# Scaling and shifting the key latents four blocks at a time in a hybrid decoder layer on eight cores

## The chip, the cores and the metric

The kernel runs on one Trainium2 chip, on all 8 of its cores, each with its own share of the rows and no traffic between them. The metric is the device time of one execution in microseconds (us), that of the slowest core; a kernel's time is the median of its runs. Engines are named as in the profile: PE is TensorE (PEld its weight loads), DVE is VectorE, ACT is ScalarE, POOL is GpSimd, SP is SyncE, which issues the loads.

## The reference, cut to what matters

One decoder layer on a sequence of 2048 rows of 1024 features, float32. The change touches the key/value latent, 256 columns of the input projection, and its RMS norm.

```python
h = rms_norm(x, g_pre) * (1.0 + scale) + shift          # rms_norm divides each row by its root mean square
proj = h @ w_in                                          # ... q latent | kv latent | rope key | gates ...
q = (rms_norm(q_lat, g_q) @ w_uq)
kv = (rms_norm(kv_lat, g_kv) @ w_ukv)                    # kv_lat: (2048, 256)
y_a = (a_b * causal_dwconv3(a_c * a_v) * silu(a_z)) @ w_conv_out
y_b = (causal_softmax_attention(q, kv, rope key) * silu(b_z)) @ w_mla_out
m = sigmoid(gate_a) * y_a + sigmoid(gate_b) * y_b
out = x + gate * rms_norm(m @ w_out, g_post)
```

## The kernel before

Each core makes its own 256 rows of the result (`OWN`), but the key latents of all 2048 rows, as 16 blocks of 128 rows (`SB`). Matrix products are made from float32 split in two parts: ACT copies a tile of weights to its high part (`w_hi`, line 844), DVE subtracts it from the tile for the low part (`w_lo`, line 751), and PE makes three passes, low by high and high by high (lines 1536, 1537) and high by low (line 1540). In the projections to 256 columns the two passes with `w_hi` go over all eight k first, and only then does PE wait for `w_lo` (`low_ready`); in the `q` units all three passes need both parts from the start.

The work is a list of units, `UNITS`, written out by `_plan`. Every engine walks the same list in the same order. At unit n ACT and DVE first prepare the weight tile of two units later (`AHEAD` = 2, in rings of `RING` = 3 tiles), then do what the unit itself asks, and then what `_behind` hangs behind it (`EXTRA`, done by each engine's `key_extra`).

The key latents come early, in the 16 `kv` units: a raw product of rows not yet divided by their root mean square. They lie in `lat`, 128 partitions x 16 blocks x 256. Once the row factor `r_tok` and the bias row `kv_bias` are known, "level" makes lat = lat * r_tok + kv_bias. It is one DVE operation (a `scalar_tensor_tensor`, line 1213) for each block, two blocks behind each of the eight `ya` units (the products `y @ w_conv_out`). Each adds 1 to the semaphore `lat_a`. Behind a `ya` unit j from 1 on (and behind the first `q` unit) ACT does "square", blocks 2j-2 and 2j-1: it waits for `lat_a` of the block, squares it into `junk_l` and sums the squares of a row (line 900). Later come "mean", "root" and "scale" on these sums, and then the transposes of the scaled latents.

So DVE's queue at a `ya` unit reads: `w_lo` of the tile two units on; `m_a` (line 1324), the unit's own product from PSUM by its gate; the level operations of two blocks. After `ya` 4 and 6 there is a `kt` unit, in which PE transposes four blocks of the rotated shared key `k_rope` (line 1656), which POOL makes (`key_turn`, lines 802 to 812, four groups of eight operations) while the `ya` units run; ACT copies the result (`kr_hi`) and DVE makes `kr_lo` (line 751). After the eighth `ya` unit come four `q` units (tiles of 768 columns, `uq`), with a `kt` unit behind the first and the third.

The end of DVE's part and the semaphores around "square":

```python
if what == "square":                    # ACT
    for b in range(first, end):
        act.wait_ge(lat_a, b + 1)
```

Of the kernel before, what the change touches and what calls it, by code (L numbers as in the profile page):

```python
# [19 lines left out]
P = 128  # L20
# [13 lines left out]
Q_LORA, KV_LORA = 384, 256  # L34
# [13 lines left out]
ALU = mybir.AluOpType  # L48
# [67 lines left out]
def _unit(kind, i, tile=None):  # L116
    if tile is not None and tile not in W_TILES:
        W_TILES.append(tile)
        TILES.append(tile)
    UNITS.append((kind, i, W_TILES.index(tile) if tile is not None else None))  # L120


def _behind(*work):
    EXTRA.setdefault(len(UNITS) - 1, []).append(work)


def _plan():
    for b in range(SB):
        _unit("kv", b, ("xt", b))
    w1 = 0  # L130
    for j in range(KQ):
        _unit("qlat", j, ("w1", w1))
        w1 += 1
    stat = 0
    for i in range(KD):
        for kind in "vcbz":
            _unit(kind, i, ("w1", w1))
            w1 += 1
            if (kind, i) == ("c", 1):
                _unit("qss", 0)  # L140
            if kind == "v":
                TILES.append(("gate", i))
            if kind == "z" or (kind == "b" and i % 2):
                TILES.append(("stat", stat))
                stat += 1
        if i == KD // 2:
            _unit("kvb", 0)
    for j in range(KD):
        _unit("ga", j, ("w1", w1 + j))
        if stat < SB:  # L150
            TILES.append(("stat", stat))
            stat += 1
        if j in (3, 4, 6, 7):
            _unit("qrt", (j % 3, j // 6))
        if j in (1, 2, 4, 5):
            _unit("qr", ((j - 1) % 3, j // 4), ("qr", j // 4))
    w1 += KD
    for j in range(KD):
        _unit("ya", j, ("w1", w1 + j))
        _behind("level", 2 * j, 2 * j + 2)  # L160
        if j in (4, 6):
            _unit("kt", (j // 2 - 2, KL))
        if j >= 1:
            _behind("square", 2 * j - 2, 2 * j)
    w1 += KD
    for pair in range(HEADS // 2):
        _unit("q", pair, ("uq", pair))
        if pair == 0:
            _behind("square", SB - 2, SB)
        if pair == 1:  # L170
            _behind("mean")
        if pair == 2:
            _behind("root")
        if pair == 3:
            _behind("scale", 0, 4)
        if pair in (0, 2):
            _unit("kt", (2 + pair // 2, KL))
    for j in range(KD):
        _unit("gb", j, ("w1", w1 + KD + j))
        if j in (0, 3, 6):  # L180
            _behind("high", j // 3)
        if j in (4, 7):
            _behind("low", j // 3 - 1)
        if j in (1, 2, 4, 5, 7):
            first = {1: 4, 2: 6, 4: 8, 5: 10, 7: 12}[j]
            _behind("scale", first, first + 2)
        if j in (2, 3, 5, 6):
            _unit("kt", ((j - 2) // 3, (j - 2) % 3))
    for j in range(KD):
        _unit("zz", j, ("w1", w1 + j))  # L190
        if j == 0:
            _behind("scale", 14, 16)
        if j == 2:
            _behind("high", 3)
            _behind("low", 2)
        if j == 5:
            _behind("low", 3)
        if j in (0, 1, 3, 4):
            _unit("kt", (2 + j // 3, j % 3))
    for first in (0, HEADS // 4):  # L200
        for a in range(KL):
            for pair in range(first, first + HEADS // 4):
                _unit("qt", (pair, a), ("uk", pair // 2))
    for half in range(2):
        _unit("gg", half)
# [139 lines left out]
def build(nc, xo, xtok, pos, cst, crow, gkv, invf, hmask, wada, xall, xt, w1, kvw, uq, qr, uk, uv, mo, wo, out):  # L345
    with ExitStack() as ctx:
        sem = lambda name: ctx.enter_context(nc.semaphore(name))
# [18 lines left out]
        r_tok = at("r_tok", 2.03125, [SB])  # L366
# [9 lines left out]
        kv_bias = at("kv_bias", 8.3125, [KVW])  # L376
# [66 lines left out]
        lat = at("lat", R + 48, [SB, KV_LORA])  # L443
# [42 lines left out]
        row_in = sem("row_in")  # L486
        kw_scaled = sem("kw_scaled")
        lat_a = sem("lat_a")
        rope_a = sem("rope_a")
        xo_in = sems("xo_in", 2)  # L490
        x_in = sems("x_in", FIRST)
# [577 lines left out]
        def _(dve):  # L1069
# [91 lines left out]
            for k in range(KD):  # L1161
                if k == KD - 1:
# [4 lines left out]
                                         in1=consts[:, C_GPRE + k:C_GPRE + k + 1], op0=ALU.add, op1=ALU.mult)\  # L1167
# [41 lines left out]
            def key_extra(what, first=0, end=0):  # L1209

                if what == "level":
                    for b in range(first, end):
                        dve.scalar_tensor_tensor(out=lat[:, b, :], in0=lat[:, b, :], scalar=r_tok[:, b:b + 1],  # L1213
                                                 in1=kv_bias[:, 0:KV_LORA], op0=ALU.mult, op1=ALU.add).then_inc(lat_a, 1)
                elif what == "mean":
                    dve.wait_ge(lat_sq, SB)
                    dve.tensor_scalar(kv_t[:, 0, :], kv_ss[:], 1.0 / KV_LORA, EPS, ALU.mult, ALU.add).then_inc(lt_step, 1)
                elif what == "root":
                    dve.wait_ge(lt_root, 1)
                    newton(kv_t[:, 2, :], kv_t[:, 1, :], kv_t[:, 0, :], lt_step, 1)  # L1220
                elif what == "low":
                    blocks = slice(4 * first, 4 * first + 4)
                    dve.wait_ge(kn_hi_r, first + 1)
                    dve.wait_ge(p_full, unit("kt", (first, KL - 1)) + 1)
                    subtract(dve, kn_lo[:, blocks, :], lat[:, blocks, :], kn_hi[:, blocks, :]).then_inc(kn_lo_r, 1)

            place = START
            for n, (kind, i, _) in enumerate(UNITS):
# [7 lines left out]
                if kind == "v":  # L1236
# [7 lines left out]
                    if i == 2:  # L1244
# [3 lines left out]
                        for k in range(KQ):  # L1248
                            dve.scalar_tensor_tensor(out=q_lat[:, k, :], in0=q_lat[:, k, :],
                                                     scalar=consts[:, C_GQ + k:C_GQ + k + 1], in1=q_sq[:, 0, :],  # L1250
                                                     op0=ALU.mult, op1=ALU.mult).then_inc(qn_f, 1)
# [8 lines left out]
                elif kind == "c":  # L1260
# [10 lines left out]
                    for tap in range(CONV_K):  # L1271
# [4 lines left out]
                        else:  # L1276
                            dve.wait_ge(cv_step, 3 * i + tap)
                            dve.scalar_tensor_tensor(out=cv, in0=u, scalar=w_tap, in1=cv, op0=ALU.mult,
                                                     op1=ALU.add).then_inc(cv_step, 1)
# [28 lines left out]
                elif kind == "ga" and i == 1:  # L1308
# [3 lines left out]
                                             op0=ALU.mult, op1=ALU.mult).then_inc(tab_sin, 1)  # L1312
# [27 lines left out]
                elif kind == "kv":  # L1340
                    if i in TAB_UNITS:
                        first = TAB_UNITS.index(i)
# [44 lines left out]
                elif kind == "qrt":  # L1387
                    tb, half = i
                    dve.wait_ge(u_act, ACT_UNITS[n])
                    rows = slice(ROPE, P)  # L1390
                    hi = turned_rows(tb, half)[rows]
                    free(subtract(dve, hi, bank(n).rearrange("p (b n) -> p b n", b=8)[rows], hi), n)
                elif kind == "qt":
# [3 lines left out]
                                                  scalar=k_gain[:, a:a + 1],  # L1397
                                                  in1=pair_rows(qt_hi, a, pair).bitcast(F32),
                                                  op0=ALU.mult, op1=ALU.subtract), n)
# [40 lines left out]
            for what, u, i in STEPS:  # L1440
# [16 lines left out]
                elif what == "out":  # L1457
                    k = TURNS[what, u, i]
                    dve.wait_ge(ol_hi_r, KL * i + KL)
                    for a in range(KL):  # L1460
                        ins = dve.scalar_tensor_tensor(out=out_columns(ol_lo, a, i), in0=turned_out(k, a), scalar=k_gain[:, a:a + 1],
                                                       in1=out_columns(ol_hi, a, i).bitcast(F32), op0=ALU.mult, op1=ALU.subtract)
# [40 lines left out]
            for tb in range(TB):  # L1503
# [3 lines left out]
                for p, q in enumerate(ROW_PIECES[tb]):  # L1507
                    _, first, width = PIECES[q]
# [3 lines left out]
                    else:  # L1512
                        dve.wait_ge(o_step, done + p)
                        dve.scalar_tensor_tensor(out=st(0), in0=o_ss[:, tb, p:p + 1], scalar=1.0 / D, in1=st(0), op0=ALU.mult,
                                                 op1=ALU.add).then_inc(o_step, 1)
# [11 lines left out]
                for f in range(2):  # L1527
                    half = slice(f * CH, (f + 1) * CH)
                    dve.scalar_tensor_tensor(out=o_fin[:, tb, half], in0=o_fin[:, tb, half], scalar=st(2),
                                             in1=x_own[:, tb, half], op0=ALU.mult, op1=ALU.add).then_inc(o_done, 1)  # L1530
# [405 lines left out]
```

## Time and profile before

| | |
|---|---|
| median of 3 runs | 508.21 us (508.02 to 508.49) |
| the profiled execution | 508.74 us |
| its span, slowest core (core 1) | 506.9 us (the 8 cores: 504.6 to 506.9) |
| PE busy | 483.9 us, 95% |
| DVE busy | 360.7 us, 71% |
| ACT busy | 282.7 us, 56% |
| POOL busy | 38.5 us, 8% |
| level operations (line 1213) | 16, at 226.7 to 248.8 us |

The profile is of one execution, on its slowest core. The execution's own time is 1.8 us longer than the span, for what lies around it. A timeline row gives start and duration in us, then engine, line, operation, what is written and read, the shape, and how often the row merges equal neighbours; idle time before it stands in brackets with what ended it. Instructions of one engine overlap a little in it: the next starts before the last one's end.

### The profile page before, as it was taken

The page shows a single profiled execution, that of the slowest core. Times are in us where ns is not written, and L with a number is a line of the kernel's source. Part 1 is how long each engine was busy: PE and PEld are TensorE (multiplying, and loading weights), DVE is VectorE, ACT ScalarE, POOL GpSimd, SP SyncE. Part 2 cuts the span into 40 slices and gives each one's busy share as a digit, 9 for nine tenths or more (in the row PEclk, how much of TensorE's full clock was granted, in tenths as well). Part 3 has the DMA queues.
Part 4 walks back from the last instruction along what each step waited for, and adds up shares of the span by engine and source line. Part 5 has one row for each costly group of instructions (what it writes and reads, how often), then busy time and mean ns, then how long its engine had stood idle before and what let it go on. Part 6 is the DMA issues. An engine that isn't in the chain of part 4 may idle for free.

```text
span 506.9 us, 9047 instructions; the slowest of 8 cores (504.6 to 506.9 us)
## 1 busy us (share of the span) xinstructions
PE 483.9 (95%) x3500; PEld 453.8 (90%) x3500; DVE 360.7 (71%) x676; ACT 282.7 (56%) x552; POOL 38.5 (8%) x52
## 2 busy tenths in 40 slices
PE   3799989999999999999899999899999999999995
PEld 1468989999999999999899999789898899899984
DVE  1466889989997876889967786566554454487675
ACT  3245377676755466557799757245433344554462
POOL 1000033000000000069600000000000000000000
PEclk9999999999999999999999999999999999999999
DMA  7999984799899999335597920000000000499702
GB/s 210 315 323 326 314 287 126 209 282 299 215 295 331 302 277 304 127 90 163 159 256 211 246 87 1 1 0 1 3 0 1 1 0 1 113 319 338 228 1 83
DMA packets 24370, 86.75 MB, mean 171 GB/s; under 512 B 2950, under 2 KB 3207, under 8 KB 23816
## 3 DMA queue, kind: packets, MB, share of 16 engines
q1 hardware_dynamic: 24328, 86.17, 56.2%
q8 instruction: 28, 0.46, 0.4%
q14 instruction: 14, 0.11, 0.1%
HBM read 83.02 MB, written 3.15 MB: 170 GB/s over the span
## 4 chain that ended last, share of the span: by engine, by line
PE 70%; DVE 12%; DMA 7%; ACT 4%; SPq 3%; issue 3%; DVEq 0%; ACTq 0%
PE psum L1536 20%; PE psum L1540 20%; PE psum L1537 19%; DVE w_lo L751 4%; DMA raw_b<-in_xt 4%; DMA raw<-in_xt 3%; PE psum L1731 3%; DVE ang L1205 2%; DVE lat L1213 2%; SPq L662 2%; PE psum L1715 2%; PE psum L1713 2%; ACT w_hi L844 1%; ACT f_hi L844 1%; PE psum L1656 1%
## 5 line engine op out<-in xcount | busy, mean ns | idle before, releaser
L1536 PE MATMUL psum<-h_lo,w_hi 128*128 128x256 f32 (+1 forms) x472 | 118.5, 288 | 0.0
L1537 PE MATMUL psum<-h_hi,w_hi 128*128 128x256 f32 (+1 forms) x472 | 117.2, 283 | 0.0
L751 DVE TENSOR_TENSOR w_lo<-raw,w_hi 128x1024 fp32r<-128x1024 f32 (+1 forms) x58 | 74.0, 1278 | 21.6 <-ACT w_hi L844 21.4
L1536 PEld LDWEIGHTS psum<-h_lo,w_hi 128*128 128x128 f32 x472 | 89.0, 189 | 0.1
L1537 PEld LDWEIGHTS psum<-h_hi,w_hi 128*128 128x128 f32 x472 | 88.8, 188 | 0.1
L1540 PE MATMUL psum<-h_hi,w_lo 128*128 128x256 f32 (+1 forms) x472 | 67.6, 285 | 0.8 <-DVE w_lo L751 0.8
L844 ACT ACTIVATE w_hi<-raw 128x1024 fp32r<-128x1024 f32 (+1 forms) x58 | 60.4, 1041 | 12.6 <-PE psum L1540 7.1
L1540 PEld LDWEIGHTS psum<-h_hi,w_lo 128*128 128x128 f32 x472 | 61.5, 188 | 1.0 <-DVE w_lo L751 1.0
L1025 ACT ACTIVATE pt_hi<-psum 128x512 fp32r<-128x512 f32 (+3 forms) x38 | 21.1, 556 | 52.5 <-PE psum L1731 52.5
L1409 DVE TENSOR_REDUCE row_max<-psum 128x1 f32<-128x512 f32 (+3 forms) x40 | 24.4, 611 | 32.9 <-PE psum L1715 20.6
L844 ACT ACTIVATE w_hi<-raw_b 128x1024 fp32r<-128x1024 f32 (+1 forms) x28 | 29.2, 1042 | 16.5 <-PE psum L1540 9.7
L1536 PE MATMUL psum<-kn_lo,pt_hi 128*128 128x256 f32 x136 | 36.9, 302 | 1.6 <-DVE o_n L1437 1.3
L751 DVE TENSOR_TENSOR w_lo<-raw_b,w_hi 128x1024 fp32r<-128x1024 f32 (+1 forms) x28 | 33.5, 1203 | 5.5 <-ACT w_hi L844 5.4
L1537 PE MATMUL psum<-kn_hi,pt_hi 128*128 128x256 f32 x136 | 34.2, 282 | 0.0
L1536 PE MATMUL psum<-kT_lo,qt_hi 128*128 128x512 f32 (+3 forms) x80 | 31.4, 393 | 0.1
L751 DVE TENSOR_TENSOR pt_lo<-psum,pt_hi 128x512 fp32r<-128x512 f32 (+3 forms) x38 | 24.1, 633 | 9.7 <-ACT pt_hi L1025 9.4
L1088 DVE SCALAR_TENSOR_TENSOR ada_raw<-ada_raw,c_row 128x1024 f32<-128x1024 f32 x16 | 19.4, 1223 | 14.7 <-DMA ada_raw<-in_wada 13.3
L1013 ACT ACTIVATE probs<-psum,neg_max 128x512 f32<-128x512 f32 (+3 forms) x40 | 24.8, 625 | 9.1 <-DVE neg_max L1420 9.1
L1537 PE MATMUL psum<-kT_hi,qt_hi 128*128 128x512 f32 (+3 forms) x80 | 29.2, 365 | 0.0
L1540 PE MATMUL psum<-kT_hi,qt_lo 128*128 128x512 f32 (+3 forms) x80 | 29.1, 364 | 0.0
L1536 PE MATMUL psum<-kw_lo,w_hi 128*128 128x320 f32 x88 | 26.3, 313 | 1.9 <-DVE h_f L1131 1.3
L1592 PE MATMUL psum<-kw_s,x_raw 128*128 128x320 f32 x80 | 25.1, 474 | 3.1 <-ACT kw_s L851 3.1
(281 smaller groups left out, 1106.5 us busy)
## 6 DMA issues: line engine op xcount, KB each, us to landing
raw<-in_w SPq DMA_DIRECT2D x45, 512.0 KB, 6.5
raw_b<-in_w SPq DMA_DIRECT2D x22, 512.0 KB, 7.1
ada_raw<-in_wada SPq DMA_DIRECT2D x16, 512.0 KB, 17.3
raw<-in_xall SPq DMA_DIRECT2D x10, 512.0 KB, 7.1
raw_f<-in_mo SPq DMA_DIRECT2D x8, 512.0 KB, 15.9
raw_f<-in_wo SPq DMA_DIRECT2D x8, 512.0 KB, 9.1
raw<-in_xt SPq DMA_DIRECT2D x7, 512.0 KB, 18.8
raw_b<-in_wada SPq DMA_DIRECT2D x6, 512.0 KB, 7.9
```

The lines of the kernel that those rows point to most:

```text
L662: sp.dma_start(ada_raw[i % ADA_RAW][:], wada[column]).then_inc(ada_in[i % ADA_RAW], 16)
L751: return eng.tensor_tensor(out_, x, hi.bitcast(F32), ALU.subtract)
L844: act.activation(w_split(j)[0][:, 0:tile_width(t)], x, ACT.Copy).then_inc(whi, 1)
L1013: act.activation(probs[:, u % 2, off:off + w], psum[:, s_bank, 0:w], ACT.Exp, bias=neg_max[:, b:b + 1], scale=SCALE, accum_out=row_sum[:, ...
L1025: act.activation(pt_hi[:, g % 3, 0:w], psum[:, 4 + k % 2, 0:w], ACT.Copy).then_inc(pt_hi_r, 1)
L1088: dve.scalar_tensor_tensor(out=x, in0=x, scalar=1.0, in1=c_row[:], op0=ALU.mult, op1=ALU.mult, accum_out=ada[:, column:column + 1])\
L1409: dve.tensor_reduce(row_max[:, b, c:c + 1], psum[:, s_bank, 0:w], AX.X, ALU.max).then_inc(mx_step, 1)
L1536: pe.matmul(out_, a[0], b[1], start=start, stop=False)
L1537: pe.matmul(out_, a[0], b[0], start=False, stop=False)
L1540: return pe.matmul(out_, a[1], b[0], start=False, stop=stop)
L1592: ins = pe.matmul(bank(n)[:, 0:KVW], x_raw[n][:, k * P:(k + 1) * P], kw_s[:, k, :], start=k == START_FIRST[n], stop=k == START_LAST[n])
L1731: ins = pe.transpose(psum[:, 4 + k % 2, m * P:(m + 1) * P], probs[:, u % 2, off:off + P], ident[:])
```

## The change

The level operations are made for four blocks at once, behind `ya` 0, 2, 4 and 6 instead of two blocks behind each. For four blocks there are two `tensor_tensor` operations on 128 x 1024 elements: a multiplication by `r_tok`, each row factor repeated over 256 columns, and an addition of `kv_bias`, repeated over four blocks. The addition waits for the multiplication by a new semaphore `lat_times_r`, and adds 4 to `lat_a`. ACT's "square" is left as it is.

```diff
     for j in range(KD):
         _unit("ya", j, ("w1", w1 + j))
-        _behind("level", 2 * j, 2 * j + 2)
+        if j % 2 == 0:
+            _behind("level", 2 * j, 2 * j + 4)
...
+        lat_times_r = sem("lat_times_r")
...
                 if what == "level":
-                    for b in range(first, end):
-                        dve.scalar_tensor_tensor(out=lat[:, b, :], in0=lat[:, b, :], scalar=r_tok[:, b:b + 1],
-                                                 in1=kv_bias[:, 0:KV_LORA], op0=ALU.mult, op1=ALU.add).then_inc(lat_a, 1)
+                    rows = slice(first, end)
+                    dve.tensor_tensor(lat[:, rows, :], lat[:, rows, :],
+                                      r_tok[:, rows].unsqueeze(2).to_broadcast([P, end - first, KV_LORA]), ALU.mult).then_inc(lat_times_r, 1)
+                    dve.wait_ge(lat_times_r, end // 4)
+                    dve.tensor_tensor(lat[:, rows, :], lat[:, rows, :],
+                                      kv_bias[:, 0:KV_LORA].unsqueeze(1).to_broadcast([P, end - first, KV_LORA]),
+                                      ALU.add).then_inc(lat_a, end - first)
```

On DVE, from the `m_a` of `ya` 0 on, its queue reads before:

```order
L1324 TENSOR_TENSOR m_a<-psum,gate_a 128x256 [waits p_free5,p_full]
L1213 SCALAR_TENSOR_TENSOR lat<-lat,r_tok,kv_bias 128x256 x2
L751 TENSOR_TENSOR w_lo<-raw,w_hi 128x1024 [waits whi]
L1324 TENSOR_TENSOR m_a<-psum,gate_a 128x256 [waits p_free6,p_full]
L1213 SCALAR_TENSOR_TENSOR lat<-lat,r_tok,kv_bias 128x256 x2
L751 TENSOR_TENSOR w_lo<-raw,w_hi 128x1024 [waits whi]
```

And the same place with the change (its lines from 490 on are numbered 1 to 6 higher):

```order
L1330 TENSOR_TENSOR m_a<-psum,gate_a 128x256 [waits p_free5,p_full]
L1215 TENSOR_TENSOR lat<-lat,r_tok 128x1024
L1218 TENSOR_TENSOR lat<-lat,kv_bias 128x1024 [waits lat_times_r]
L753 TENSOR_TENSOR w_lo<-raw,w_hi 128x1024 [waits whi]
L1330 TENSOR_TENSOR m_a<-psum,gate_a 128x256 [waits p_free6,p_full]
L753 TENSOR_TENSOR w_lo<-raw,w_hi 128x1024 [waits whi]
```

The two small operations behind `ya` 1 are gone, and what stood for two blocks behind `ya` 0 is now two operations of four times the width. The second place is DVE's queue from the `m_a` of `ya` 6 to the `w_lo` tiles of the second and third `q` unit, before:

```order
L1324 TENSOR_TENSOR m_a<-psum,gate_a 128x256 [waits p_free1,p_full]
L1213 SCALAR_TENSOR_TENSOR lat<-lat,r_tok,kv_bias 128x256 x2
L751 TENSOR_TENSOR kr_lo<-psum,kr_hi 128x512 [waits u_act]
L751 TENSOR_TENSOR w_lo<-raw,w_hi 128x768 [waits whi]
L1324 TENSOR_TENSOR m_a<-psum,gate_a 128x256 [waits p_free3,p_full]
L1213 SCALAR_TENSOR_TENSOR lat<-lat,r_tok,kv_bias 128x256 x2
L751 TENSOR_TENSOR w_lo<-raw,w_hi 128x768 [waits whi]
```

With the change:

```order
L1330 TENSOR_TENSOR m_a<-psum,gate_a 128x256 [waits p_free1,p_full]
L1215 TENSOR_TENSOR lat<-lat,r_tok 128x1024
L1218 TENSOR_TENSOR lat<-lat,kv_bias 128x1024 [waits lat_times_r]
L753 TENSOR_TENSOR kr_lo<-psum,kr_hi 128x512 [waits u_act]
L753 TENSOR_TENSOR w_lo<-raw,w_hi 128x768 [waits whi]
L1330 TENSOR_TENSOR m_a<-psum,gate_a 128x256 [waits p_free3,p_full]
L753 TENSOR_TENSOR w_lo<-raw,w_hi 128x768 [waits whi]
```

The level work of the last two blocks, which stood behind the `w_lo` of the second `q` unit, now stands ahead of it. The queues of PE, ACT, POOL and SP are the same instruction by instruction.

## Rows read from the trace of the kernel before

**Rows 1.** The page, busy time and share of the span.

```profile
PE 483.9 (95%) x3500; PEld 453.8 (90%) x3500; DVE 360.7 (71%) x676; ACT 282.7 (56%) x552; POOL 38.5 (8%) x52
```

**Rows 2.** Busy time of each engine in two stretches (from:to, length, engines).

```profile
226.30:243.20 16.90, 16.90 (x140) 16.57 (x138) 16.87 (x24) 10.84 (x28) 16.51 (x24) 1.00 0.45 135
243.20:250.30 7.10, 5.13 (x42) 4.85 (x41) 7.10 (x12) 5.10 (x16) 5.24 (x9) 1.00 0.60 146
```

**Rows 3.** What PE waited for, 200 to 252 us (total, times, longest).

```profile
PE psum L1536 <- ACT w_hi L844: 1.6, 1, 1.6
PE psum L1536 <- DVE w_lo L751: 0.3, 1, 0.3
```

**Rows 4.** Timeline of PE: start, duration, operation.

```profile
232.40 1.22 PE L1540 MATMUL psum<-y_hi,w_lo 128*128 128x256 f32 x8
...
244.84 0.35 PE L1536 MATMUL psum<-qn_lo,w_hi 128*128 128x256 f32 x1 [1.62 <-ACT w_hi L844]
...
247.06 0.60 PE L1656 MATMUL psum<-ident,k_rope 128*128 128x128 f32 x4
248.01 0.35 PE L1536 MATMUL psum<-qn_lo,w_hi 128*128 128x256 f32 x1 [0.35 <-DVE w_lo L751]
```

**Rows 5.** Timeline of DVE, the `ya` units and the first `q` units.

```profile
226.67 1.25 DVE L1213 SCALAR_TENSOR_TENSOR lat<-lat,r_tok,kv_bias 128x256 f32<-128x256 f32 x2
227.84 1.48 DVE L751 TENSOR_TENSOR w_lo<-raw,w_hi 128x1024 fp32r<-128x1024 f32 x1
...
229.58 1.36 DVE L1213 SCALAR_TENSOR_TENSOR lat<-lat,r_tok,kv_bias 128x256 f32<-128x256 f32 x2
230.87 1.48 DVE L751 TENSOR_TENSOR w_lo<-raw,w_hi 128x1024 fp32r<-128x1024 f32 x1
232.27 0.41 DVE L1324 TENSOR_TENSOR m_a<-psum,gate_a 128x256 f32<-128x256 f32 x1
232.60 1.36 DVE L1213 SCALAR_TENSOR_TENSOR lat<-lat,r_tok,kv_bias 128x256 f32<-128x256 f32 x2
...
243.49 1.20 DVE L751 TENSOR_TENSOR w_lo<-raw,w_hi 128x768 fp32r<-128x768 f32 x1
...
246.83 1.03 DVE L751 TENSOR_TENSOR w_lo<-raw,w_hi 128x768 fp32r<-128x768 f32 x1
```

**Rows 6.** What PE waited for after 250 us, the first of three rows.

```profile
PE psum L1536 <- DVE o_n L1437: 1.3, 1, 1.3
```

**Rows 7.** Timeline of DVE where POOL is idle.

```profile
123.94 0.43 DVE L1076 TENSOR_TENSOR r_q<-r_q 128x256 f32<-128x256 f32 x1
124.40 0.42 DVE L1078 SCALAR_TENSOR_TENSOR q_sq<-r_q,q_sq 128x256 f32<-128x256 f32 x1
...
271.74 1.22 DVE L751 TENSOR_TENSOR kn_lo<-lat,kn_hi 128x1024 fp32r<-128x1024 f32 x1
272.88 1.22 DVE L751 TENSOR_TENSOR w_lo<-raw,w_hi 128x1024 fp32r<-128x1024 f32 x1
```

**Rows 8.** Line 1191, both inputs repeated (duration min/median/max in ns).

```profile
L1191 DVE TENSOR_TENSOR ang<-pos_f,inv_f x1: 758/758/758, 72.4 to 72.4; 128x576 f32<-128x576 f32 x1
```

**Rows 9.** Timeline of POOL, the rotated key.

```profile
225.29 1.32 POOL L802 TENSOR_TENSOR rt_k<-lat_r,cos_t 128x128 f32<-128x128 f32 x1
...
228.32 1.32 POOL L811 TENSOR_TENSOR k_rope<-rt_k 128x128 f32<-128x128 f32 x1
229.61 0.46 POOL L812 TENSOR_TENSOR k_rope<-rt_k 128x128 f32<-128x128 f32 x1
...
242.65 0.64 POOL L812 TENSOR_TENSOR k_rope<-rt_k 128x128 f32<-128x128 f32 x1
```

**Rows 10.** Timeline of ACT, the first squares and the next weight tile.

```profile
227.35 0.42 ACT L900 ACTIVATE junk_l<-lat 128x256 f32<-128x256 f32 x1 [4.26 <-DVE lat L1213]
...
228.37 1.05 ACT L844 ACTIVATE w_hi<-raw 128x1024 fp32r<-128x1024 f32 x1
```

## The prediction, made before the changed kernel ran

> **What bounds the kernel now.** I read the profile's page first: PE is busy for 95% of the span, DVE for 71% [rows 1], so over the whole kernel PE is the bound. A change on DVE matters only where DVE sets PE's pace, and the mean doesn't tell where that is. The level operations lie between 226.7 and 248.8 us, so I took the busy times of that stretch [rows 2]. There DVE is busy for all of it, 16.87 of 16.90 us and 7.10 of 7.10, while PE is full in the first part and has 2.0 idle of 7.1 us in the second. PE's waits name two idle times, 1.6 us put down to ACT's `w_hi` and 0.3 us to DVE's `w_lo` [rows 3].
>
> The timelines tell which engine it is. PE starts the second `q` unit at 248.01 [rows 4], 0.15 us after DVE ended its `w_lo` at 246.83 + 1.03 = 247.86 [rows 5]. It starts the first at 244.84, again 0.15 us after its `w_lo`, which ended at 243.49 + 1.20 = 244.69. So the 1.6 us are DVE's lateness too, though the waits view puts them down to ACT. In `ya` 4 the low pass starts at 232.40 [rows 4], at the end of a `w_lo` that started at 230.87 and took 1.48. DVE is thus the bound from the first level operation to 247.86, with no idle time of its own, and what is added to its queue there comes out at the second `q` unit nearly one for one.
>
> After that PE bounds again. Its largest wait after 250 us is 1.3 us, for an `o_n` at the start of the attention [rows 6], which hangs on PE's own earlier work and shifts with it. I see nothing there with a clock of its own that would absorb a delay.
>
> **The change, part by part.** I count DVE's time up to the `w_lo` of the second `q` unit.
>
> *Removed:* seven of the eight pairs of small operations stand ahead of that `w_lo`. From start to next start the first costs 227.84 - 226.67 = 1.17 us, one like the others 230.87 - 229.58 = 1.29 [rows 5]; the other five read 1.28 to 1.30. Together 1.17 + 6 x 1.29 = 8.9 us.
>
> *Added:* all four pairs of wide operations stand ahead of it, as the last one moved past this `w_lo`. An operation of 128x1024 with both inputs in SBUF takes 1.22 us, 1.14 from start to start, where POOL is idle (272.88 - 271.74) [rows 7]. While POOL works it takes 1.48, and 232.27 - 230.87 = 1.40 from start to start [rows 5]. A repeated input doesn't make it faster: 128x576 with both inputs repeated took 758 ns [rows 8], 1.3 ns an element, more than the 1.22 us / 1024 = 1.2 ns of a wide one. The addition waits for the end of the multiplication, so that one costs its whole duration and the gap of such a dependence, 124.40 - 123.94 - 0.43 = 0.03 [rows 7]. A pair is at least 1.22 + 0.03 + 1.14 = 2.4 us, and at most 1.48 + 0.03 + 1.40 = 2.9. I take 2.8, near the upper end, because POOL's operations run through this stretch now, and a slower DVE only keeps them there longer; the little off is for the addition, ahead of which POOL has had its turn already. Four pairs: 11.2 us.
>
> What the width saves is turns: POOL delays each DVE operation once, by 1.40 - 1.14 = 0.26 us, and there are now 8 of these delays instead of 16. But the fused operation passed over the elements once, and the new form passes twice. The Trainium skill ("SBUF — State Buffer", section "Who interferes with whom") has it that a DVE instruction with two SBUF inputs and a GpSimd instruction that reads SBUF exclude each other and the second to issue blocks until the first finishes. The trace agrees in kind: POOL's operation at 228.32, issued under a `w_lo`, took 1.32 us against 0.46 for the one after it [rows 9]. If each wide operation had to sit out a whole POOL operation of 0.46 instead of 0.26, the eight would cost 8 x 0.20 = 1.6 us more; I keep the measured 0.26.
>
> *The later release of `lat_a`:* ACT's first squares now wait for the end of the whole pair. ACT then needs 228.37 - 227.35 = 1.02 us for two squares and 1.05 for the next `w_hi` [rows 10], about 2.15 us with the handovers. Meanwhile DVE has only one `w_lo` and an `m_a`, 1.40 + 0.33 (232.60 - 232.27) = 1.73 [rows 5], and then stands before the `w_lo` that needs this `w_hi`. That is a new idle time on DVE of 0.4 us, behind the levels at `ya` 0 and `ya` 2. Behind the one at `ya` 4 a `kr_lo` of 0.6 us fills it, behind `ya` 6 the next tile is early enough. Together 0.9 us at most; if DVE's late work elsewhere hides it, 0.
>
> *Free:* the new semaphore costs nothing beyond the dependence above. ACT, PE, POOL and SP issue what they did. The loads wait for `w_lo` of four tiles earlier and shift with it; the queue of SP holds nothing else there.
>
> **Sum:** 11.2 - 8.9 + 0.9 = +3.2 us. I take 3.1, for the idle 0.9 also lets POOL get on. Against the profiled execution, 508.74 us, that is 511.8; the median lies 0.5 lower, at 508.21, so I forecast **511.3 us**. Bounds: 4 x 2.4 - 8.9 + 0 = +0.7; 4 x 2.9 - 8.9 + 0.9 = +3.6, to which a late POOL can add.
>
> **The rivals.**
>
> *Half hidden.* POOL's delays vanish for wide operations and DVE's new idle is covered: +0.7 to +1.6 us, 508.9 to 509.8. Against it: every `w_lo` of 1024 in the stretch paid the 0.26. It decides if a pair costs under 2.5 us.
>
> *Faster, ACT was the bound.* The waits view names `w_hi`, ACT stood idle before every pair of squares for want of `lat`, and now every second pair finds its blocks ready. If ACT's `w_hi` held up PE, the 1.6 + 0.3 us of PE's waits go: 508.2 - 1.9 = 506.3. For it speaks the view's own label; against it that both starts follow `w_lo` by 0.15 us, and that DVE had no idle time in which to wait for ACT. It would need a pair of wide operations under 8.9 / 4 = 2.2 us, while two starts alone are 2.3.
>
> *POOL late.* POOL's first 24 operations (three groups) go from 225.29 to the start of the last at 242.65, 0.755 us each [rows 9]. Each wide operation lets one POOL operation in where two small ones let in two, so per two `ya` units 6 rather than 8 get through, in about 6.7 us: 1.1 us each. The third group would be done at 225.3 + 24 x 1.1 = 251.7, and PE's transpose of it, now at 247.06 [rows 4], is needed before the second `q` unit. It would start after 251.7 + 0.4 for the transpose, at 252.2 instead of 248.01: +4.2 to +4.7, 512.4 to 512.9. It decides if POOL's pace is over 1.06 us, since the forecast has that unit start at 251.1. The gaps at `kr_lo` and in DVE's idle times speak against it.
>
> *No effect:* the schedule absorbs it somewhere I don't see.
>
> **How the numbers follow.** Forecast 0.68; half hidden 0.12; POOL late 0.12; faster 0.05; no effect 0.03. A measurement of this kernel tells about 0.2%, 1.0 us, from no change. Slower by over that: 0.68 + 0.12 + half of the half-hidden case, 0.86. Within: the other half and no effect, 0.09. Faster 0.05. The range takes in the forecast's bounds, the upper half of the half-hidden case and most of the late POOL: 509.2 to 512.8 us.
>
> **What would show it.** In the profile after: eight wide operations, about 1.48 us each, and 2.8 from the start of a multiplication to the start of what follows the addition; DVE idle for some 0.4 us before the second `w_lo` behind each of the first two wide pairs, released by `w_hi`; the low pass of `ya` 4 about 1 us later than 232.40, PE waiting for `w_lo` in `ya` 4, 5 and 7 and in both `q` units; the second `q` unit at about 251.1; from there on the same durations as before, only shifted. It is wrong if a pair costs 2.4 (POOL yields), if the second `q` unit is not late, or if it is late and the shift is gone by the start of the attention. If the transpose at 247.06 becomes what PE waits for, POOL is the cause.

## The result

The changed kernel is slower. Its ratio to the kernel before is 1.0107 (95% interval 1.0083 to 1.0132), which on 508.2 us is 513.7 us, +5.4 us; its two undisturbed executions took 513.58 and 513.87 us. The forecast was 511.3 us with a range of 509.2 to 512.8, so the direction held and the size did not. In several kernels of this study, this one among them, most executions had cores whose clock was held down, which makes plain medians (529.59 us here) useless, so times are given as ratios where there is one and otherwise read on cores at full clock.

To compare such kernels I use one stretch of a core's timeline, from PE's first matmul of `ya` 0 to its first matmul of the first `gb` unit, that is the `ya` and `q` units. It repeats within 0.05 us on cores 0, 1 and 3 of the kernel before, 36.28 to 36.32 us (on core 1 from 218.80 to 255.11). In the change it is 41.6 to 41.9 us on the same cores and again on cores 0 and 3 of a later run: +5.3 to +5.6 us, all of the loss. The stretch in each kernel, on cores at full clock:

| kernel | `ya` 0 to `gb` 0, us | median span of the cores at full clock, us | ratio to before |
|---|---|---|---|
| before | 36.3 | 504.0 | 1 |
| the change | 41.6 to 41.9 | 509.4 | 1.0107 |
| e1 transposes of the rotated key later | 38.6 | 506.0 | |
| e2 four small operations together | 35.95 | 503.5 | 1.000 |
| e3 two blocks wide | 39.2 | 506.6 | 1.007 |
| e7 before, more work on POOL | 37.8 to 38.3 | 505.7 | 1.0047 |
| e10 change, squares later | 41.6 | 509.2 | |
| e11 both later | 38.6 | 506.1 | |

(The spans are from the runs of the study, on three chips; before has 504.0 on each of them.)

**The profile after.** What PE waited for from 200 to 265 us, on core 1 of the change:

```profile
PE psum L1662 <- POOL k_rope L814: 4.7, 2, 3.1
PE psum L1546 <- DVE w_lo L753: 1.4, 1, 1.4
```

Before, the same view named DVE and ACT for 0.3 and 1.6 us [rows 3]; POOL was not in it. Now the largest wait is for POOL's `k_rope`, twice. PE's timeline in the same core shows where:

```profile
229.53 1.22 PE L1546 MATMUL psum<-y_hi,w_lo 128*128 128x256 f32 x8 [1.37 <-DVE w_lo L753]
...
241.68 0.63 PE L1662 MATMUL psum<-ident,k_rope 128*128 128x128 f32 x4 [1.56 <-POOL k_rope L814]
...
250.43 1.09 PE L1662 MATMUL psum<-ident,k_rope 128*128 128x128 f32 x4 [3.10 <-POOL k_rope L814]
251.17 0.56 PE L1542 MATMUL psum<-qn_lo,w_hi 128*128 128x256 f32 x1
...
251.75 0.41 PE L1546 MATMUL psum<-qn_hi,w_lo 128*128 128x256 f32 x1
251.96 0.41 PE L1542 MATMUL psum<-qn_lo,w_hi 128*128 128x256 f32 x1
...
253.44 0.28 PE L1546 MATMUL psum<-qn_hi,w_lo 128*128 128x256 f32 x1
253.56 0.28 PE L1542 MATMUL psum<-qn_lo,w_hi 128*128 128x256 f32 x1
```

The two transposes are the second and third of the rotated key. This core is 1.44 us earlier than before's when the first level operation starts (225.23 against 226.67), so the third transpose, at 250.43 instead of 247.06 [rows 4], is late by 3.37 + 1.44 = 4.8 us, and the second `q` unit, at 251.17 instead of 248.01, by 4.6. (251.17 looks like the forecast's 251.1, but only because this core is early: on the scale of before it is 252.6.) Then the matmuls themselves are slower: one starts every 0.21 us at 251.75, where 0.12 is normal and is back at 253.44. The view of busy time by stretch shows the granted clock as a share of the full one, 0.62, behind the five engines' busy times:

```profile
250.40:254.00 3.60, 3.57 (x20) 3.60 (x21) 1.65 (x2) 1.34 (x2) 3.52 (x7) 0.62 0.93 288
```

From its first matmul to that of the third `q` unit, the second takes 254.27 - 251.17 = 3.10 us, against 250.29 - 248.01 = 2.28 before. So on this core it is 4.6 + 0.8 = 5.4 us: PE's wait for a late POOL, and the clock that fell behind it. The waits are the same on cores 0, 2, 3 and 7, but the lower clock cost more there: the stretch is 41.9 us on cores 0, 2 and 3, and 43.0 on core 7, where the granted clock was 0.50 over 249 to 252 us and 0.61 over 252 to 256.

DVE in the same stretch:

```profile
225.23 1.45 DVE L1215 TENSOR_TENSOR lat<-lat,r_tok 128x1024 f32<-128x1024 f32 x1
226.78 1.30 DVE L1218 TENSOR_TENSOR lat<-lat,kv_bias 128x1024 f32<-128x1024 f32 x1
228.00 1.47 DVE L753 TENSOR_TENSOR w_lo<-raw,w_hi 128x1024 fp32r<-128x1024 f32 x1
229.40 0.41 DVE L1330 TENSOR_TENSOR m_a<-psum,gate_a 128x256 f32<-128x256 f32 x1
230.21 1.50 DVE L753 TENSOR_TENSOR w_lo<-raw,w_hi 128x1024 fp32r<-128x1024 f32 x1 [0.40 <-ACT w_hi L846]
231.64 0.41 DVE L1330 TENSOR_TENSOR m_a<-psum,gate_a 128x256 f32<-128x256 f32 x1
231.97 1.21 DVE L1215 TENSOR_TENSOR lat<-lat,r_tok 128x1024 f32<-128x1024 f32 x1
233.29 1.29 DVE L1218 TENSOR_TENSOR lat<-lat,kv_bias 128x1024 f32<-128x1024 f32 x1
234.50 1.48 DVE L753 TENSOR_TENSOR w_lo<-raw,w_hi 128x1024 fp32r<-128x1024 f32 x1
...
247.21 1.15 DVE L753 TENSOR_TENSOR w_lo<-raw,w_hi 128x768 fp32r<-128x768 f32 x1
```

A pair costs 228.00 - 225.23 = 2.77 us the first time and 234.50 - 231.97 = 2.53 the second; the other two are 2.54 and 2.53, so the four make 10.4 us. The 0.40 us of idle time before the second `w_lo`, released by ACT, is there twice. The `w_lo` of the second `q` unit ends at 248.36, 23.1 us after the first level's start, against 21.2 before: DVE's queue is 1.9 us longer, and PE is held 4.6, because POOL is later still:

```profile
223.86 1.32 POOL L804 TENSOR_TENSOR rt_k<-lat_r,cos_t 128x128 f32<-128x128 f32 x1
...
226.96 1.43 POOL L807 TENSOR_TENSOR rt_k<-lat_r,cos_t 128x128 f32<-128x128 f32 x1
228.47 1.32 POOL L813 TENSOR_TENSOR k_rope<-rt_k 128x128 f32<-128x128 f32 x1
229.75 0.46 POOL L814 TENSOR_TENSOR k_rope<-rt_k 128x128 f32<-128x128 f32 x1
...
249.84 0.45 POOL L814 TENSOR_TENSOR k_rope<-rt_k 128x128 f32<-128x128 f32 x1
```

From the first start to that of the 24th operation, the last of the third group, POOL needs 25.98 / 23 = 1.13 us an operation, against 0.755 before [rows 9]. It ends at 250.29, and PE's transpose starts 0.14 us later. A POOL operation issued under a wide one reads 1.3 to 1.5 us, one that meets none 0.46.

### The profile page after: what moved, and what is told of

Same layout as the page of the kernel before. It is cut to its first block, busy times and chain, and to the rows that moved or that the text cites. A ratio compares the mean times of both kernels' runs of the same rounds, so it can differ in the third digit from the quotient of the medians.

```text
span 527.7 us, 9043 instructions; the slowest of 8 cores (510.2 to 527.7 us)
## 1 busy us (share of the span) xinstructions
PE 503.4 (95%) x3500; PEld 473.4 (90%) x3500; DVE 361.7 (69%) x668; ACT 282.7 (54%) x552; POOL 45.3 (9%) x52
## 4 chain that ended last, share of the span: by engine, by line
PE 71%; DVE 7%; DMA 7%; POOL 6%; ACT 3%; SPq 3%; issue 2%; DVEq 0%; ACTq 0%; POOLq 0%
PE psum L1542 20%; PE psum L1546 20%; PE psum L1543 20%; DMA raw_b<-in_xt 4%; DMA raw<-in_xt 3%; PE psum L1737 3%; DVE w_lo L753 2%; DVE ang L1207 2%; PE psum L1719 2%; PE psum L1721 2%; SPq L664 1%; POOL k_rope L813 1%; PE psum L1662 1%; ACT w_hi L846 1%; POOL k_rope L814 1%
## 5 line engine op out<-in xcount | busy, mean ns | idle before, releaser
L1542 PE MATMUL psum<-h_lo,w_hi 128*128 128x256 f32 (+1 forms) x472 | 122.6, 295 | 0.0
L1543 PE MATMUL psum<-h_hi,w_hi 128*128 128x256 f32 (+1 forms) x472 | 121.2, 290 | 0.0
L1542 PEld LDWEIGHTS psum<-h_lo,w_hi 128*128 128x128 f32 x472 | 93.1, 197 | 0.1
L1543 PEld LDWEIGHTS psum<-h_hi,w_hi 128*128 128x128 f32 x472 | 92.9, 197 | 0.1
L1546 PE MATMUL psum<-h_hi,w_lo 128*128 128x256 f32 (+1 forms) x472 | 69.6, 292 | 0.8 <-DVE w_lo L753 0.8
L1546 PEld LDWEIGHTS psum<-h_hi,w_lo 128*128 128x128 f32 x472 | 63.7, 197 | 1.2 <-DVE w_lo L753 1.2
L1415 DVE TENSOR_REDUCE row_max<-psum 128x1 f32<-128x512 f32 (+3 forms) x40 | 24.4, 611 | 38.3 <-PE psum L1721 23.9
L1542 PE MATMUL psum<-kn_lo,pt_hi 128*128 128x256 f32 x136 | 38.9, 314 | 1.2 <-DVE o_n L1443 0.9
L1542 PE MATMUL psum<-kT_lo,qt_hi 128*128 128x512 f32 (+3 forms) x80 | 33.3, 416 | 0.1
L1542 PEld LDWEIGHTS psum<-kn_lo,pt_hi 128*128 128x128 f32 x136 | 27.9, 205 | 1.6 <-DVE o_n L1443 1.1
L1543 PEld LDWEIGHTS psum<-kn_hi,pt_hi 128*128 128x128 f32 x136 | 27.9, 205 | 0.0
```

The costliest lines, as they stand in the source:

```text
L1415: dve.tensor_reduce(row_max[:, b, c:c + 1], psum[:, s_bank, 0:w], AX.X, ALU.max).then_inc(mx_step, 1)
L1542: pe.matmul(out_, a[0], b[1], start=start, stop=False)
L1543: pe.matmul(out_, a[0], b[0], start=False, stop=False)
L1546: return pe.matmul(out_, a[1], b[0], start=False, stop=stop)
```

## The experiments

The theories were: *POOL late* (the wide operations block POOL, PE waits for `k_rope`), *DVE queue* (the longer work on DVE is the cost), *late `lat_a`* (ACT waits for the whole pair before its squares and holds up its next `w_hi`), and under them *port*: DVE's operations with two inputs in SBUF and POOL's take turns.

**e1: PE needs the rotated key later, in the changed kernel.**

```diff
-        if j in (4, 6):
-            _unit("kt", (j // 2 - 2, KL))
+        if j in (4, 7):
+            _unit("kt", (j // 5, KL))
...
-        if pair in (0, 2):
-            _unit("kt", (2 + pair // 2, KL))
+        if pair in (2, 3):
+            _unit("kt", (pair, KL))
```

> The changed kernel with the same operations on every engine, but PE's second and third transposes of the rotated key moved back in the list of units: behind ya 7 and q 2 instead of behind ya 6 and q 0, and the fourth behind q 3 (it was behind q 2). Theory POOL late: what costs 5.4 us (1.0107) is that PE stands before the third transpose for POOL's third group (3.10 us of waiting, then 0.8 us at the lower clock). With the need later, no wait for k_rope is left, PE's clock stays at its higher level, and only DVE's queue is left: its w_lo of the second q unit came 23.47 us after the first level's m_a began, against 21.53 before, so about +1.9 us to the kernel before (ratio 1.002 to 1.006). Theory DVE queue (the forecast): the wide pairs on DVE are the whole cost; DVE's work is the same here, so about +5.4 us stays (ratio 1.009 or more).

Measured: 38.6 us in the stretch, +2.3 to before, where the change had +5.4; the median span is 506.0 against 504.0. DVE, ACT and POOL do the same work as in the change. PE's waits there:

```profile
PE psum L1546 <- DVE w_lo L753: 2.0, 2, 1.4
PE psum L1542 <- DVE w_lo L753: 1.5, 1, 1.5
PE psum L1662 <- POOL k_rope L814: 0.5, 1, 0.5
```

The edit gives back 3.1 of the 5.4 us; the rest waits for DVE. Not all of the 3.1 need be POOL's. A `kr_lo` of 0.6 us moved too, to behind the `w_lo` of the second `q` unit, which ends 22.6 us after the first level's start instead of 23.1, and PE waits for that `w_lo` here. So POOL's lateness, with the clock that falls behind it, is 2.6 (an estimate, 3.1 less these 0.5) to 3.1 us.

**e2: the placement alone**, four small fused operations behind every second `ya` unit.

```diff
-        _behind("level", 2 * j, 2 * j + 2)
+        if j % 2 == 0:
+            _behind("level", 2 * j, 2 * j + 4)
```

> The kernel before with the placement of the change alone: the fused small operation, four of them behind ya 0, 2, 4 and 6. Theory POOL late: each small operation still lets one POOL operation in, so POOL keeps its pace (0.76 us, at most 0.85), no wait for k_rope appears, and the only cost is that all four pairs stand ahead of the w_lo of the second q unit: one pair more, +1.1 to +1.3 us, less if DVE's waits fall (ratio 1.000 to 1.004). Theory late lat_a (ACT stands before its squares for want of a level, and its w_hi holds the rest): the wait is that of the placement, so most of the 5.4 us shows here too (ratio over 1.006).

Measured: ratio 1.000 (0.9989 to 1.0012), 35.95 us, no wait for `k_rope`. The placement costs nothing; it even gains 0.35 us in the stretch, since one `w_lo` in two now finds POOL's turn already past (1.21 us instead of 1.48).

**e3: the width alone**, a multiplication and an addition for two blocks behind each `ya` unit.

```diff
-        if j % 2 == 0:
-            _behind("level", 2 * j, 2 * j + 4)
+        _behind("level", 2 * j, 2 * j + 2)
...
-                    dve.wait_ge(lat_times_r, end // 4)
+                    dve.wait_ge(lat_times_r, end // 2)
```

> The changed kernel with the placement of before: behind each ya unit one multiplication and one addition on 128x512 (two blocks), 16 operations as before. Theory POOL late: POOL gets as many turns as before, in a DVE unit that is longer by 0.4 to 0.6 us, so its pace is about 0.85 to 0.9 us and the third group is in time for the transpose; no or little wait for k_rope. DVE's queue is longer: a pair costs 1.7 to 1.85 us against 1.29, seven of them stand ahead, +3.0 to +3.9 us (ratio 1.006 to 1.008). Theory late lat_a: the release is as early as before, so the cost falls to under 1 us. That two passes cost nothing would show as a ratio of 1.000.

Measured: ratio 1.007 (1.005 to 1.009), 39.2 us, +2.9. The release is as early as before, yet half of the loss is there: two passes in place of one cost at this placement too. DVE's pair on core 0:

```profile
228.19 0.67 DVE L1214 TENSOR_TENSOR lat<-lat,r_tok 128x512 f32<-128x512 f32 x1
228.97 0.76 DVE L1217 TENSOR_TENSOR lat<-lat,kv_bias 128x512 f32<-128x512 f32 x1
229.66 1.48 DVE L752 TENSOR_TENSOR w_lo<-raw,w_hi 128x1024 fp32r<-128x1024 f32 x1
```

It takes 1.47 us against 1.29 [rows 5]; I had expected 1.7 to 1.85. PE waits 1.6 us for `k_rope` in three waits of at most 1.0, which I had not expected either, and 2.1 us for `w_lo`, about as before. POOL needs 1.0 us an operation here (22.93 us from the first start to the 24th, by 23), against 0.755: one issued under an operation of 128x512 reads 0.9 us, where under one of 128x256 it was 0.64. So this run does not separate the second pass on DVE from a late POOL; the second pass acts through both.

**e4 and e5: POOL out of DVE's way, in the kernel before.** POOL's rotation is held until the level operations are done (e4) or three quarters done (e5), and PE's transposes are moved back, to behind q 3 and gb 0, 1, 2. The diff is e4's; e5 has 12 in the place of `SB`, which is 16.

```diff
+                    pool.wait_ge(lat_a, SB)
...
-        if j in (4, 6):
-            _unit("kt", (j // 2 - 2, KL))
...
-        if pair in (0, 2):
-            _unit("kt", (2 + pair // 2, KL))
+        if pair == 3:
+            _unit("kt", (0, KL))
...
+        if j in (0, 1, 2):
+            _unit("kt", (j + 1, KL))
```

> The kernel before with POOL's rotation of the key held until all 16 level operations are done (POOL waits for lat_a = 16), and the four transposes of the rotated key moved back to behind q 3 and gb 0, 1, 2. Theory port (each DVE operation with two inputs in SBUF pays about 0.26 us for a POOL operation that is running, and the other way round): a pair of level operations falls from 1.29 to about 0.8 us, w_lo from 1.40 to 1.15, DVE is no longer the bound in the ya units, and PE's 2.0 us of waiting before the q units go: about -1.9 us (ratio 0.995 to 0.998). Theory DVE queue without the port (the operations are slow for another reason, such as their operands or PE's and the loads' traffic): pairs stay at 1.29 us, ratio 1.000 or more.

e4: ratio 1.0063 (1.0038 to 1.0087), so as a time it failed. Its trace shows the theory right and the timing wrong. DVE on core 3:

```profile
223.81 1.22 DVE L751 TENSOR_TENSOR w_lo<-raw,w_hi 128x1024 fp32r<-128x1024 f32 x1
...
225.28 0.87 DVE L1214 SCALAR_TENSOR_TENSOR lat<-lat,r_tok,kv_bias 128x256 f32<-128x256 f32 x2
226.07 1.21 DVE L751 TENSOR_TENSOR w_lo<-raw,w_hi 128x1024 fp32r<-128x1024 f32 x1
```

The small pair fell from 1.29 to 0.79 us and `w_lo` from 1.48 to 1.22; PE has no wait for DVE left, but stands 2.2 to 3.3 us for `k_rope` in the `gb` units, as POOL now starts too late, and on some cores its clock falls behind that (0.80 of the full one over 258 to 262 us on core 4).

> As the run with POOL after the levels (kernel before, fused small operations), but POOL starts the rotation when 12 of the 16 blocks are levelled instead of 16; the transposes of the rotated key stay behind q 3, gb 0, 1 and 2. In the run before this one PE waited 2.2 to 3.3 us for k_rope at the third and fourth transpose, since POOL's groups take about 4.6 us each. Theory port: POOL is done some 4.5 us earlier, no wait for k_rope is left, DVE has slack enough (2.26 us a unit against PE's 2.88) to bear the last two pairs under POOL, and PE is full from ya 0 to the gb units: 2.0 us faster than before plus up to 0.6 for smaller waits, ratio 0.994 to 0.997. If something else bounds this stretch (ACT, which was full ahead of the gb units), the ratio is 0.998 or more.

e5: ratio 0.994 (0.9926 to 0.9953), 503.34 us against 506.62, without one wait of PE between 190 and 300 us. It is faster than both kernels: the kernel before lost 3 us here. The shorter operations of e4 say that this is POOL and DVE getting into each other's way; but the edit also takes two `kr_lo` of 0.6 us out of DVE's queue ahead of the second `q` unit, and no run has that alone.

**e6: the same two edits in the changed kernel.**

> The changed kernel (wide operations, four blocks) with the same two edits: POOL's rotation starts once 12 blocks are levelled, the transposes behind q 3, gb 0, 1, 2. Theory POOL late and port: the change costs only through POOL and through DVE's queue where DVE is the bound; without POOL beside it a wide pair takes 1.22 + 0.1 + 1.14 = 2.4 us for four blocks, DVE needs (2.4 + 2 x 1.48) / 2 = 2.7 us a unit against PE's 2.88, so PE stays the bound and this kernel is within 0.002 of the run with the fused operations (0.994 to 0.999 of before). Theory DVE queue or late lat_a alone: the wide form costs 2 us or more here too (ratio 1.000 or more).

Measured: 36.85 us in the stretch, where e5 has 32.1; up to the first score product in the attention it is 94.9 us against 89.95. (Three of the four transposes have moved out of the stretch, so these two compare with each other, not with 36.3.) No wait for `k_rope` is left, and the wide form still costs 5 us: the expectation was wrong. DVE on core 3, while POOL is still idle:

```profile
223.02 1.22 DVE L1216 TENSOR_TENSOR lat<-lat,r_tok 128x1024 f32<-128x1024 f32 x1
224.34 1.23 DVE L1219 TENSOR_TENSOR lat<-lat,kv_bias 128x1024 f32<-128x1024 f32 x1
225.48 1.22 DVE L753 TENSOR_TENSOR w_lo<-raw,w_hi 128x1024 fp32r<-128x1024 f32 x1
226.62 0.42 DVE L1331 TENSOR_TENSOR m_a<-psum,gate_a 128x256 f32<-128x256 f32 x1
227.69 1.23 DVE L753 TENSOR_TENSOR w_lo<-raw,w_hi 128x1024 fp32r<-128x1024 f32 x1 [0.66 <-ACT w_hi L847]
...
229.17 1.21 DVE L1216 TENSOR_TENSOR lat<-lat,r_tok 128x1024 f32<-128x1024 f32 x1
```

A pair is 2.46 us, as foreseen, but two units take 229.17 - 223.02 = 6.15 us, 0.66 of them waiting for ACT, and PE's two take 5.76. ACT's part:

```profile
228.57 1.04 ACT L847 ACTIVATE w_hi<-raw 128x1024 fp32r<-128x1024 f32 x1
231.75 0.42 ACT L903 ACTIVATE junk_l<-lat 128x256 f32<-128x256 f32 x1 [2.14 <-DVE lat L1219]
```

The squares wait for the addition, the next `w_hi` for the squares, and DVE for that `w_hi`.

**e7: POOL made slower, in the kernel before**, by four operations on 128x64 in each of its first three groups, whose results nothing reads.

```diff
+                if g < 3:
+                    for n in range(4):
+                        at_n = (4 * g + n) * 64
+                        pool.tensor_tensor(extra_out[:, at_n:at_n + 64].rearrange("p (b n) -> p b n", b=4), rt_k[:, n, :, 0:16],
+                                           rt_k[:, (n + 1) % 4, :, 0:16], ALU.mult)
```

> The kernel before with POOL's pace made worse and nothing else: four more POOL operations on 128x64 in each of the first three groups (products of rt_k into unused memory), 36 operations instead of 24 up to the end of the third group. DVE, ACT and PE issue what they did. Theory POOL late: POOL's pace of 0.755 us an operation puts the end of the third group at about 225.3 + 36 x 0.7 = 250.5 to 252.5 us, where PE wanted it at 247.06, so PE waits for k_rope at the second and third transpose, 5 us or so in all, its clock falls after the long wait, and the ratio is 1.007 to 1.012, as for the change, with DVE's operations untouched. Theory DVE queue: POOL is 8% busy and off the path, ratio 1.000 to 1.002.

Measured: ratio 1.0047 (1.0029 to 1.0066), with DVE's, ACT's and PE's instructions untouched. PE's transposes of the rotated key on core 3:

```profile
239.26 0.63 PE L1662 MATMUL psum<-ident,k_rope 128*128 128x128 f32 x4 [1.98 <-POOL k_rope L818]
246.79 0.63 PE L1662 MATMUL psum<-ident,k_rope 128*128 128x128 f32 x4 [1.87 <-POOL k_rope L818]
```

So a late POOL slows this kernel without help from DVE, which *DVE queue* excluded. The size, 2.4 us, is less than half of the 5 us that I expected: the four added operations took 2.4, 2.4 and 1.95 us in the three groups, not 2.8, and PE's 4.3 us of waiting for POOL (core 3) stand partly in place of the 2.0 us for which it waited for DVE before.

**e8: the change again**, unaltered.

> The changed kernel again, unaltered, on the chip of these runs, to have it beside the others. Both theories: ratio to the kernel before 1.008 to 1.013, from ya 0 to the first gb unit 41.7 us against 36.3, PE waiting for k_rope 1.6 and 3.1 us.

Measured: 41.7 to 41.95 us in the stretch on cores 0, 1 and 3, 4.6 us of waiting for `k_rope`; the median span is 509.4 against 504.0 us, 1.0107 of it. On core 2 the stretch is 43.1 us with the same waits, as PE's clock stayed low longer (0.50 of the full one over 247 to 250 us, 0.54 over 250 to 254).

**e9, e10, e11: ACT's squares one unit later**, in e6, in the change and in e1.

```diff
-        if j >= 1:
-            _behind("square", 2 * j - 2, 2 * j)
+        if j >= 2:
+            _behind("square", 2 * j - 4, 2 * j - 2)
...
         if pair == 0:
-            _behind("square", SB - 2, SB)
+            _behind("square", SB - 4, SB - 2)
         if pair == 1:
+            _behind("square", SB - 2, SB)
```

> The changed kernel with POOL out of the way (rotation after 12 levelled blocks, transposes behind q 3, gb 0, 1, 2) and ACT's squares one unit later: behind ya j the blocks 2j-4 and 2j-3, the last four behind q 0 and q 1. Without the later squares DVE stood 0.66 us before the second w_lo behind each wide pair and two ya units took 6.15 us against PE's 5.76. Theory late lat_a: ACT now squares blocks that are ready, makes w_hi in time, and two units need 6.15 - 0.66 = 5.5 us on DVE, under PE's 5.76, so PE is the bound and the time is that of the fused operations under the same two edits: ratio 0.994 to 0.997. Theory DVE queue (two passes over the data cost what they take): 4.5 us over it stays, ratio over 1.002.

e9: 34.56 us in the stretch, 2.3 less than e6, and ratio 0.9994 (0.9984 to 1.0005). DVE's idle times of 0.66 are gone, so they were ACT's. But 2.45 us over e5 remain, for which I had no term. PE's timeline on core 0 has them:

```profile
226.47 1.22 PE L1548 MATMUL psum<-y_hi,w_lo 128*128 128x256 f32 x8 [0.79 <-DVE w_lo L754]
...
242.55 0.35 PE L1544 MATMUL psum<-qn_lo,w_hi 128*128 128x256 f32 x1 [1.19 <-DVE w_lo L754]
```

and 0.39 us for `k_rope` after the stretch. 0.79 + 1.19 = 2.0 us of the 2.45 come of the lump: at the first and at the last pair 2.5 us of DVE work stand ahead of a `w_lo` that PE needs sooner, though DVE's mean pace would do.

> The changed kernel with ACT's squares one unit later and nothing else; POOL and the transposes as in the change. Theory of two causes in a row: DVE's two idle times of 0.4 us go, but POOL's third group is as late as before or later (it used those idle times), so PE still stands about 3 us before the third transpose: 0 to 0.8 us faster than the change, from ya 0 to the first gb unit 41 to 41.9 us. Theory late lat_a as the whole cause: near the kernel before, 36.3 to 37.5 us.

e10: 41.6 us, as the change, with waits of 0.6 and 4.0 us for `k_rope`. With POOL late, curing the release gains nothing.

> The changed kernel with the transposes of the rotated key later (behind ya 4, ya 7, q 2, q 3) and ACT's squares one unit later. Both delays beside DVE's own work are taken away, so what is left to the kernel before is DVE's queue: four wide pairs at 2.5 to 2.8 us ahead of the w_lo of the second q unit, 10.4 us in sum, for seven small ones of 8.9, +1.5 us; from ya 0 to the first gb unit 37.6 to 38.0 us against 36.3 before, 38.6 with the transposes alone moved, and 41.7 in the change. Theory POOL or late lat_a alone: 36.3 to 36.6.

e11: 38.6 us on cores 2 and 3, as in e1; I had expected 37.6 to 38.0. The two idle times of 0.40 us on DVE went, but nothing came back at PE. What it waited for on core 2:

```profile
PE psum L1663 <- POOL k_rope L815: 3.0, 3, 1.2
PE psum L1547 <- DVE w_lo L754: 1.4, 1, 1.4
```

The 1.4 us in `ya` 3 are there as in e1; the 2.1 us for later `w_lo` are gone, and 3.0 us for `k_rope` stand in their place. DVE without idle times leaves POOL fewer gaps: from the first start to the 24th it takes 25.9 us, against 25.1 in e1. So, other than I had expected, this run does not leave DVE's queue as the only limit: the 2.3 us over before hold DVE's lump at `ya` 3 and again a late POOL.

**e12: four small operations together, POOL out of the way.**

> Four fused small operations behind every second ya unit, with POOL out of the way (rotation after 12 levelled blocks, transposes behind q 3, gb 0, 1, 2); squares as in the change. Against the run with wide operations under the same edits (from ya 0 to the first gb unit 36.85 us) only the form differs. The first block's lat_a comes after 0.4 us instead of 2.5. Theory late lat_a: ACT is not held, PE is the bound, 32.1 to 32.4 us, ratio 0.994 to 0.996. Theory placement: grouping four blocks costs by itself, 33.5 us or more.

Measured: 32.28 us and ratio 0.994 (0.9919 to 0.9962), as e5. With the same placement the wide form needs 36.85. The fused form takes 1.58 us for four blocks with POOL idle, the wide one 2.46.

## Why the prediction was wrong

*Right:* that DVE set the pace in this stretch before the change, that the change lengthens its queue, and that the loss comes out here and passes to the end nearly one for one. That the second pass costs more than the saved turns give back (e3), and the idle time of 0.40 us on DVE behind the first two pairs, were as described, as was PE's `o_n` wait of 1.3 us at the start of the attention, unchanged.

*The step that failed* is the choice between the forecast and the rival *POOL late*, which had 0.12. The rival's own working was good: a POOL operation every 1.1 us (1.13 measured), and a second `q` unit late by 4.2 to 4.7 us (4.6). I set it aside because `kr_lo` and DVE's idle times would let POOL catch up. They are already in the 1.13 us. The rule that I gave, that it decides from a pace of 1.06 us, already stood against my forecast. So what held up the second `q` unit was not DVE's `w_lo` but the transpose ahead of it, waiting for POOL. e1 puts this step, with the clock, at 2.6 to 3.1 of the 5.4 us.

*The wide pair was over-sized:* 2.8 us forecast, 2.53 for three of four. Where a unit without level operations or a pause lies ahead, POOL has had its turn, and the multiplication takes 1.21 instead of 1.48 us. On the other side the addition starts not 0.03 but 0.11 us after the multiplication's end (231.97 + 1.21 to 233.29). Four pairs are 10.4 us instead of 11.2, and the end of the `w_lo` that I counted to is 1.9 us late instead of 3.1; the rest of that difference is mostly `w_lo` tiles that no longer met POOL, as the one at 236.72 with 1.23 us on this core.

*Missing:* the fall of PE's clock after the long wait, 0.8 us on the core shown and more on others. Without it the rival's 4.6 us would have been 512.8, the edge of the range.

*One place was wrong too:* I had PE's first wait in the low pass of `ya` 4, late by 1 us. It came in `ya` 3, 1.37 us, since the first wide pair already stands ahead of the `w_lo` of `ya` 3; by `ya` 4 the delay to before is 1.5 us. PE's other waits were for `k_rope`, not for the `w_lo` of `ya` 5 and 7 and of the `q` units. The sum is not touched by it, but it is the lump that e9 later showed by itself.

*The late release* was given 0.9 us. Beside a late POOL it is worth nothing that shows in the stretch (e10 to the change, e11 to e1), without POOL 2.3 us (e6 to e9). It is one of three limits that lie close behind each other: POOL, ACT's squares, and the lump ahead of `w_lo`. Taking one away shows the next. How much each would cost alone in the unedited schedule can't be said from these runs, as they overlap; the split 3.1 and 2.3 is by the order in which they were taken away, and e3 and e11, which were to show DVE's queue without a late POOL, both had one. The causes are shown; their sizes in the unedited schedule stay open.

## What to carry to other kernels

Replacing a fused pass by two wider ones saves turns against GpSimd but doubles the elements: alone on DVE, four blocks took 1.58 us fused and 2.46 us wide. An engine that is 8% busy can still be late: where two engines take turns at a port, count what the longer operation does to the other one's pace, and compare with when its product is needed. If a rival's threshold is already passed by your own numbers, it is the forecast.

## What the runs showed of the hardware

- DVE and POOL took turns: POOL got one operation in for each DVE operation with two SBUF inputs, whatever its width, and now and then one more where DVE ran `m_a`, which reads PSUM, or stood idle: eight in two `ya` units before, five or six in the change. The Trainium skill ("SBUF — State Buffer", section "Who interferes with whom") tells of the two excluding each other; here that cost DVE 0.26 us for each operation that met one of POOL's, and POOL about the length of DVE's: its 0.46 us read 0.64 under 256 columns, 0.9 under 512 and 1.3 to 1.5 under 1024.
- PE's granted clock fell to its lower level, 1.2 GHz, after 3.10 us of idling, and was back at 2.4 GHz by 253.4 us (0.62 of full clock over 250.40 to 254.00). After 1.62 us of idling in the kernel before, it did not fall [rows 4; clock 1.00 in rows 2]. After waits of 1.97 and 1.98 us in e7 the four transposes took 1.07 us on core 0 and 0.63 on core 3: the same wait, with and without a fall. How long it stayed low differed as well, with the same waits of 1.55 and 3.10 us: back by 253.4 us on core 1 of the change, still at 0.61 over 252 to 256 us on core 7.
